# A hybrid attention and conv-MLP block: low halves of the late weights on VectorE alone, and the first conv tap on ScalarE

## The chip, the cores and the metric

The kernel runs on all 8 cores of one Trainium2 chip. Each core computes 256 of the 2048 output positions (and recomputes what it needs of the positions before them); no core talks to another. The metric is the device time in microseconds of the slowest core, the median of several executions.

## The reference

One transformer-like layer over 16 learned meta frames and 2048 frames of width 1024, all in float32. The part after the mixers is the one that is changed here:

```python
h = h + jnp.concatenate([a, p], axis=-1) @ w_out[l]          # a: attention, p: pooling
up = causal_dwconv(rmsnorm(h, norm2_g[l]) @ w_up[l], conv_w[l], conv_b[l])
gate, val = up[..., :D_FF], up[..., D_FF:]                   # D_FF = 2688
h = h + (jax.nn.silu(gate) * val) @ w_down[l]
y = rmsnorm(h, normf_g)
```

`causal_dwconv` is a depthwise convolution of three taps over positions: `y[t] = b + w0 h[t-2] + w1 h[t-1] + w2 h[t]`, per channel.

## The kernel before

Channels lie on the 128 partitions and positions on the free axis. A core works on `QN` = 258 positions in the late stages, its own 256 (`OWN`) and two before them for the convolution.

**Split products.** Every float32 weight tile of 128 x 1024 (512 KB) is loaded into a raw buffer, copied by ScalarE into a rounded "high half" (`split_hi`, type fp32r), and the difference raw - high is the "low half" (`split_lo`). Data tiles are split in the same way. A product then takes three matmuls per block of 128 x 128 (`PASSES`: high x high, high x low, low x high), 24 for a tile of eight blocks.

**The stream of weights.** `STREAM` lists all weight tiles in the order of their use: K, V, Q, pooling weights, eight output tiles (`("out", 0)` to `("out", 7)`), and then the MLP's: gate and value tiles 0 and 1, and from step 2 on gate `j`, value `j`, down `j-2`. `LATE` is the index of the fourth output tile, `("out", 3)`. From there on the raw data go through four buffers (`raw_late`), and the halves through eight pairs of slots (`slot_v`, `slot_k`). The sync queue issues the loads in the order of the stream; a load waits until the low half of the tile four places before it is made, since that frees its raw buffer. `lo_on_vector(i)` says which engine makes the low half of tile `i`: before, from `LATE` on, GpSimd makes most, and VectorE output tiles 4 and 6 and down tiles 2 to 19.

**The output stage.** TensorE makes eight output tiles. For each (`m` = 0..7), VectorE adds the residual (`h2`, L1062), ScalarE copies the scaled sum to `xg.hi` (L769) and squares it (L773), VectorE makes `xg.lo` (L1047) and adds up the squares (L1057). ScalarE makes one weight's high half per pass. TensorE starts the first gate and value tile, sums the squares over partitions (L1315), and VectorE and ScalarE make `rstd` of it.

**The MLP loop.** There are `FT` = 21 steps. In step `j`, TensorE makes gate tile `j`, value tile `j` (L1135, three PSUM banks in turn) and the down product of step `j-2` (L1412), 72 matmuls together. VectorE scales each up tile by `rstd` (L1085, `up_out`), makes the first tap with the bias (L1090, `tap_done`), adds the other two (L1093), multiplies SiLU(gate) by value (L1110, `prod_done`), and makes the low half of the hidden tile (L1098, `hid_lo`). ScalarE makes the SiLU (L786), the hidden high half (L793, `hid_hi`) and the high halves of the weights that are two steps ahead (L599). Each engine runs its queue strictly in the order in which the code is written; semaphores with counts order the engines among themselves. `w_hi` counts the high halves made so far.

Of the kernel before, what the change touches and what calls it, by code (L numbers as in the profile page):

```python
# [18 lines left out]
ALU = mybir.AluOpType  # L19
# [85 lines left out]
def lo_on_vector(i):  # L105

    if i < RESIDENT:
        return i < 2 or i % 2 == 1
    kind, n = STREAM[i]
    return kind == "down" and 2 <= n < FT - 1 or (kind, n) in (("q", 1), ("q", 3), ("out", 4), ("out", 6))  # L110


def lo_count(i):

    return sum(lo_on_vector(j) == lo_on_vector(i) for j in range(i + 1))


# [62 lines left out]
def encoder_block(nc, i_, out):  # L180
    with ExitStack() as ctx:
# [122 lines left out]
        xg_hi, xg_lo, mean2, root2, rstd2 = (sem(n) for n in ("xg_hi", "xg_lo", "mean2", "root2", "rstd2"))  # L304
        up_done, up_out, tap_done = sem("up_done"), sem("up_out"), sem("tap_done")
        conv_done = [sem(f"conv_done{w}") for w in range(2)]
# [13 lines left out]
        def const(name, n=None):  # L320
            c = small[:, SMALL[name]]
            return c if n is None else c[:, n:n + 1]

        def lo_sem(i):
# [109 lines left out]
        def _(pool):  # L434
# [128 lines left out]
            for h in range(3, HEADS):  # L563
                key_lo(h)
                if h in OUT_EARLY:
                    for i in OUT_EARLY[h]:
                        split_lo(i)
                    after(OUT_EARLY[h][-1])
            for i in range(LATE, len(STREAM)):
                if not lo_on_vector(i):  # L570
                    split_lo(i)
            for m in range(KT // 2 - 1):
# [11 lines left out]
        def _(act):  # L584
# [192 lines left out]
            act.wait_ge(mean2, 1)  # L777
            nc.scalar.activation(rstd[:, 0:QN], rstd[:, 0:QN], ACT.Sqrt).then_inc(root2, 1)
            for j in range(FT):
                ahead = [i for i in range(done, min(len(STREAM), AT["gate", j] + AHEAD + 3))]  # L780
                done += len(ahead)
                for i in ahead[:1]:
                    split_hi(i)
                s = j % 2
                act.wait_ge(conv_done[0], j + 1)
                nc.scalar.activation(cv[0][s][:, :], cv[0][s][:, :], ACT.Silu).then_inc(silu_done, 1)  # L786
                for i in ahead[1:]:
                    split_hi(i)
                act.wait_ge(prod_done, j + 1)
                if j >= 2:  # L790

                    act.wait_ge(dn_done, j - 1)
                nc.scalar.activation(hid[s].hi[:, :], cv[1][s][:, :], ACT.Copy).then_inc(hid_hi, 1)  # L793
# [17 lines left out]
        def _(dve):  # L811
# [208 lines left out]
            for h in range(HEADS):  # L1020
                for n in range(NS):
# [11 lines left out]
                    if h == HEADS - 1:  # L1033
# [4 lines left out]
                        if n in (7, 9, 11, 13):  # L1038
                            cat_lows(3 + (n - 7) // 2)
            reciprocals(PAIRS - 1, 0, RECIPS)  # L1040
            normalise(PAIRS - 1)
            cat_lows(KT - 1)
            split_lo(AT["out", 4])

# [15 lines left out]
            for m in range(KT):  # L1060
                dve.wait_ge(out_done, m + 1)
                nc.vector.tensor_tensor(h2[:, m, :], out_ps[m % 3][:, 0:QN], x_own[:, m, :], ALU.add) \  # L1062
                    .then_inc(h2_done, 1)
                dve.wait_ge(h2_done, m + 1)
                xg_lows(m)
                if m == 1:
                    split_lo(AT["out", 6])
                if m >= 2:
                    add_square(m - 1)
            add_square(KT - 1)  # L1070
            dve.wait_ge(stat2_done, 1)
            nc.vector.tensor_scalar(rstd[:, 0:QN], turn_ps[:, 0:QN], 1.0 / D, EPS, ALU.mult, ALU.add).then_inc(mean2, 1)
# [3 lines left out]

            def taps(j, w):

                c0 = SMALL["conv"].start + 4 * (2 * j + w)
                return [small[:, c0 + t:c0 + t + 1] for t in range(4)]  # L1080

            def convolve(j, w):
                u, to, t = 2 * j + w, cv[w][j % 2], taps(j, w)
                dve.wait_ge(up_done, u + 1)
                nc.vector.tensor_tensor(up[w][:, :], up_ps[u % 3][:, 0:QN], rstd[:, 0:QN], ALU.mult).then_inc(up_out, 1)  # L1085
                dve.wait_ge(up_out, u + 1)
                if w == 1 and j >= 2:

                    dve.wait_ge(hid_lo, j - 1)
                nc.vector.tensor_scalar(to[:, :], up[w][:, 2:QN], t[2], t[3], ALU.mult, ALU.add).then_inc(tap_done, 1)  # L1090
                for tap in (1, 0):
                    dve.wait_ge(tap_done, 2 * u + 2 - tap)
                    nc.vector.scalar_tensor_tensor(to[:, :], up[w][:, tap:OWN + tap], t[tap], to[:, :], ALU.mult,  # L1093
# [7 lines left out]
            for j in range(FT):  # L1101
                if j and lo_on_vector(AT["down", j - 1]):
                    split_lo(AT["down", j - 1])
                convolve(j, 0)
                if j:
                    hidden_lo(j - 1)
                convolve(j, 1)
                dve.wait_ge(silu_done, j + 1)
                dve.wait_ge(conv_done[1], j + 1)
                nc.vector.tensor_tensor(cv[1][j % 2][:, :], cv[0][j % 2][:, :], cv[1][j % 2][:, :], ALU.mult) \  # L1110
                    .then_inc(prod_done, 1)
            hidden_lo(FT - 1)
            for m in range(KT // 2):
# [404 lines left out]
```

## Time and profile before

| | us |
|---|---|
| median of 3 runs (lowest to highest) | 638.77 (638.45 to 639.22) |
| span of the profiled execution, slowest core | 652.2 |
| spans of all eight cores | 649.9 to 652.2 |
| TensorE / VectorE / ScalarE / GpSimd busy in the span | 593.3 / 429.6 / 285.2 / 250.6 |

The span goes from the first to the last instruction of one profiled execution; no other time of that execution is given. In rows, PE is TensorE, DVE is VectorE, ACT is ScalarE, POOL is GpSimd, and SPq is the sync queue that issues transfers. "x2" behind a row of an order of time means two like instructions in a row, merged, with the time from the start of the first to the end of the last. Instructions of one engine overlap slightly: the next one can start before the last one's end.

### The profile page before, as it was taken

What the parts mean: (1) busy time and instruction counts of PE and PEld (TensorE: products, weight loads), DVE (VectorE), ACT (ScalarE), POOL (GpSimd) and SP (SyncE); (2) the same over time, 40 slices, a digit from 0 to 9 for tenths busy, and PEclk for the clock granted to TensorE, in tenths of its full rate; (3) what the DMA queues carried; (4) which work ended last, traced back from release to release, by engine and by line L of the source; (5) the groups of instructions that cost most, each with busy time, mean ns of one, the idle gap of its engine ahead of it and who ended that gap; (6) DMA issues with size and microseconds to landing.
All of it is one profiled execution on the core that took longest, in us unless ns stands there. A gap on an engine that the chain in (4) does not pass through costs nothing.

```text
span 652.2 us, 10920 instructions; the slowest of 8 cores (649.9 to 652.2 us)
## 1 busy us (share of the span) xinstructions
PE 593.3 (91%) x4308; PEld 561.8 (86%) x4308; DVE 429.6 (66%) x666; ACT 285.2 (44%) x534; POOL 250.6 (38%) x139
## 2 busy tenths in 40 slices
PE   3799999999999798999999999859999899999974
PEld 3699999999999788788878889859998898898873
DVE  4962242242231686657676653878999999999994
ACT  6613413413415452566575665553334334334324
POOL 5522112202202652945252202646454554554522
PEclk9799999999999977888888889969999999999988
DMA  8420220121200421113111133544444544544501
GB/s 241 159 65 2 65 65 5 61 65 29 101 1 34 130 70 44 33 34 98 32 34 34 36 128 98 194 129 129 130 157 144 185 159 143 183 158 149 179 0 65
DMA packets 22306, 61.52 MB, mean 94 GB/s; under 512 B 1776, under 2 KB 10096, under 8 KB 21616
## 3 DMA queue, kind: packets, MB, share of 16 engines
q1 hardware_dynamic: 22256, 60.83, 30.0%
q8 instruction: 35, 0.57, 0.3%
q14 instruction: 15, 0.12, 0.1%
HBM read 55.54 MB, written 1.05 MB: 87 GB/s over the span
## 4 chain that ended last, share of the span: by engine, by line
PE 53%; DVE 36%; issue 5%; ACT 3%; DMA 3%; DVEq 0%; SPq 0%; ACTq 0%
PE bank L1135 16%; PE bank L1201 15%; DVE cv L1093 11%; PE bank L1284 10%; DVE cv L1090 8%; PE bank L1233 3%; PE bank L1274 3%; PE bank L1275 2%; DVE slot_k_lo L816 2%; DVE up L1085 2%; DVE slot_v_lo L816 2%; DVE cv L1110 2%; DVE hid_lo L1098 2%; PE bank L1412 1%; DMA small<-in_small 1%
## 5 line engine op out<-in xcount | busy, mean ns | idle before, releaser
L1284 PE MATMUL bank<-prob,V 128*65 128x258 f32 (+2 forms) x272 | 92.7, 430 | 1.0 <-ACT sums L675 1.0
L662 ACT ACTIVATE prob<-bank,gate 128x258 f32<-128x258 f32 (+2 forms) x136 | 63.0, 470 | 64.2 <-PE bank L1275 48.0
L439 POOL TENSOR_TENSOR slot_k_lo<-raw_late,slot_k_hi 128x1024 fp32r<-128x1024 f32 x24 | 58.1, 2424 | 84.9 <-ACT slot_k_hi L599 84.9
L1093 DVE SCALAR_TENSOR_TENSOR cv<-up,small,cv 128x256 f32<-128x256 f32 x84 | 79.1, 941 | 3.0
L439 POOL TENSOR_TENSOR slot_v_lo<-raw_late,slot_v_hi 128x1024 fp32r<-128x1024 f32 x24 | 58.1, 2427 | 54.7 <-ACT slot_v_hi L599 54.7
L1135 PE MATMUL bank<-xT_hi,WK_hi 128*128 128x256 f32 (+1 forms) x256 | 74.8, 292 | 4.4 <-DVE xT_lo L824 2.5
L1201 PE MATMUL bank<-WV_hi,xT_hi 128*128 128x260 f32 x272 | 78.2, 288 | 0.0
L1201 PE MATMUL bank<-WV_hi,xT_lo 128*128 128x260 f32 x272 | 77.0, 283 | 0.0
L1201 PE MATMUL bank<-WV_lo,xT_hi 128*128 128x260 f32 x272 | 76.8, 282 | 0.0
L453 POOL TENSOR_TENSOR x_sq<-x_sq 128x1024 f32<-128x1024 f32 (+2 forms) x21 | 31.2, 1486 | 113.5 <-ACT x_sq L607 112.4
L1135 PE MATMUL bank<-xT_lo,WK_hi 128*128 128x256 f32 (+1 forms) x256 | 74.0, 289 | 0.0
L1135 PE MATMUL bank<-xT_hi,WK_lo 128*128 128x256 f32 (+1 forms) x256 | 73.5, 287 | 0.0
L1233 PE MATMUL bank<-Q,K 128*128 128x258 f32 (+2 forms) x136 | 54.2, 400 | 8.2 <-DVE gate L993 5.7
L855 DVE TENSOR_TENSOR K<-bank,rstd 128x256 f32<-128x256 f32 (+1 forms) x32 | 13.6, 424 | 70.3 <-PE bank L1135 70.3
L1274 PE MATMUL bank<-Q,K 128*128 128x258 f32 (+2 forms) x136 | 58.3, 428 | 0.0
L506 POOL TENSOR_TENSOR K<-K 64x2064 fp32r<-64x2064 f32 x8 | 37.2, 4649 | 54.0 <-ACT K L654 53.8
L1135 PE MATMUL bank<-xg_hi,slot_v_hi 128*128 128x258 f32 x176 | 52.9, 301 | 4.0 <-DVE h L1062 4.0
L1135 PEld LDWEIGHTS bank<-xT_hi,WK_hi 128*128 128x128 f32 x256 | 49.8, 194 | 5.8 <-DVE xT_lo L824 3.2
L1090 DVE TENSOR_SCALAR cv<-up,small 128x256 f32<-128x256 f32 x42 | 52.6, 1252 | 1.5
L1135 PE MATMUL bank<-xg_lo,slot_v_hi 128*128 128x258 f32 x176 | 51.5, 293 | 0.0
L1135 PE MATMUL bank<-xg_hi,slot_v_lo 128*128 128x258 f32 x176 | 51.5, 292 | 0.0
L1201 PEld LDWEIGHTS bank<-WV_hi,xT_hi 128*128 128x128 f32 x272 | 51.2, 188 | 0.2
(199 smaller groups left out, 1814.3 us busy)
## 6 DMA issues: line engine op xcount, KB each, us to landing
raw_late<-in_w_gate SPq DMA_DIRECT2D x21, 512.0 KB, 4.4
raw_late<-in_w_value SPq DMA_DIRECT2D x21, 512.0 KB, 4.2
raw_late<-in_w_down SPq DMA_DIRECT2D x21, 512.0 KB, 3.7
x_raw<-in_xb SPq DMA_DIRECT2D x7, 1024.0 KB, 6.1
K<-K SPq DMA_DIRECT2D x8, 516.0 KB, 4.2
raw_late<-in_w_out SPq DMA_DIRECT2D x5, 512.0 KB, 6.7
raw_first<-in_w_v SPq DMA_DIRECT2D x4, 520.0 KB, 13.6
raw<-in_w_q SPq DMA_DIRECT2D x4, 512.0 KB, 6.4
```

Of the source, the lines that this page charges most:

```text
L439: nc.gpsimd.tensor_tensor(w.lo[:, part], raw[raw_slot(i)][:, 0:width(i)], w.hi[:, part].bitcast(F32), ALU.subtract).then_inc(w_lo_pool, 1)
L453: nc.gpsimd.tensor_tensor(x_sq[:, 0:half, 0:n], x_sq[:, 0:half, 0:n], x_sq[:, half:2 * half, 0:n], ALU.add).then_inc(add_done, 1)
L506: nc.gpsimd.tensor_tensor(K1[h % 2][rows, :], K32[rows, h // 2, :], K2[h % 2][rows, :].bitcast(F32), ALU.subtract).then_inc(klo_done, 1)
L662: nc.scalar.activation(prob[s % PROBS][:, c0:QN], score_ps[s % 3][:, c0:QN], ACT.Exp, scale=SCALE, bias=gate[:, n, h:h + 1]).then_inc(exp_ ...
L816: nc.vector.tensor_tensor(w.lo[:, part], raw[raw_slot(i)][:, 0:width(i)], w.hi[:, part].bitcast(F32), ALU.subtract).then_inc(w_lo_dve, 1)
L1090: nc.vector.tensor_scalar(to[:, :], up[w][:, 2:QN], t[2], t[3], ALU.mult, ALU.add).then_inc(tap_done, 1)
L1093: nc.vector.scalar_tensor_tensor(to[:, :], up[w][:, tap:OWN + tap], t[tap], to[:, :], ALU.mult, ALU.add).then_inc(tap_done if tap else con ...
L1135: mm = nc.tensor.matmul(dst, w.part(a)[:, w0 + k * P:w0 + (k + 1) * P], moving(b, k), start=first and x == 0 and y == 0, stop=last and x = ...
L1201: mm = nc.tensor.matmul(v_ps[v % 4][:, 0:VH], xT.part(a)[:, k, f0:f0 + P], WV.part(c)[:, w0:w0 + VH], start=k == 0 and y == 0, stop=k == K ...
L1233: mm = nc.tensor.matmul(ps[:, c0:QN], K2[h % 2][:, k0:k0 + P], Q2[:, h, c0:QN], start=True, stop=True)
L1274: nc.tensor.matmul(ps[:, c0:QN], K2[h % 2][:, k0:k0 + P], Q2[:, h, c0:QN], start=True, stop=False)
L1284: nc.tensor.matmul(o_ps[h % 2][0:VD, c0:QN], V32[:, n, h, :], prob[s % PROBS][:, c0:QN], start=n == 0, stop=True, skip_group_check=True).t ...
```

## The change

From `LATE` on, all low halves are made on VectorE and none on GpSimd. In the output stage they stand at fixed places, one per pass. In the MLP loop, `step_splits(j)` gives the two or three tiles whose halves are made in step `j`; ScalarE and VectorE both go by it. The first tap with its bias becomes an activation on ScalarE, `Identity(scale * x + bias)` with the tap and the bias as per-channel operands, and has a semaphore of its own, `tap_set`.

```diff
@@ lo_on_vector
-    return kind == "down" and 2 <= n < FT - 1 or (kind, n) in (("q", 1), ("q", 3), ("out", 4), ("out", 6))
+    return i >= LATE or (kind, n) in (("q", 1), ("q", 3))
+def step_splits(j):
+    first = AT["gate", 0] + AHEAD if j == 0 else AT["gate", j - 1] + AHEAD + 3
+    return list(range(first, min(len(STREAM), AT["gate", j] + AHEAD + 3)))
@@ GpSimd
-            for i in range(LATE, len(STREAM)):
-                if not lo_on_vector(i):
-                    split_lo(i)
@@ ScalarE
+            def first_tap(j, w):
+                u, t = 2 * j + w, taps(j, w)
+                act.wait_ge(up_out, u + 1)
+                if w == 1 and j >= 2:
+                    act.wait_ge(hid_lo, j - 1)
+                nc.scalar.activation(cv[w][j % 2][:, :], up[w][:, 2:QN], ACT.Identity, scale=t[2], bias=t[3]) \
+                    .then_inc(tap_set, 1)
             for j in range(FT):
-                ahead = [i for i in range(done, min(len(STREAM), AT["gate", j] + AHEAD + 3))]
-                done += len(ahead)
+                ahead = step_splits(j)
+                first_tap(j, 0)
                 for i in ahead[:1]:
                     split_hi(i)
+                first_tap(j, 1)
                 s = j % 2
                 act.wait_ge(conv_done[0], j + 1)
                 nc.scalar.activation(cv[0][s][:, :], cv[0][s][:, :], ACT.Silu).then_inc(silu_done, 1)
...
@@ VectorE, output stage
             reciprocals(PAIRS - 1, 0, RECIPS)
+            split_lo(LATE)
             normalise(PAIRS - 1)
             cat_lows(KT - 1)
-            split_lo(AT["out", 4])
+            split_lo(LATE + 1)
...
                 xg_lows(m)
-                if m == 1:
-                    split_lo(AT["out", 6])
+                split_lo(LATE + 2 + m)
                 if m >= 2:
                     add_square(m - 1)
             add_square(KT - 1)
+            for i in range(LATE + 2 + KT, AT["gate", 0] + AHEAD):
+                split_lo(i)
@@ VectorE, MLP
+            def scale_up(j, w):
+                u = 2 * j + w
+                dve.wait_ge(up_done, u + 1)
+                nc.vector.tensor_tensor(up[w][:, :], up_ps[u % 3][:, 0:QN], rstd[:, 0:QN], ALU.mult).then_inc(up_out, 1)
             def convolve(j, w):
                 u, to, t = 2 * j + w, cv[w][j % 2], taps(j, w)
-                dve.wait_ge(up_done, u + 1)
-                nc.vector.tensor_tensor(up[w][:, :], up_ps[u % 3][:, 0:QN], rstd[:, 0:QN], ALU.mult).then_inc(up_out, 1)
                 dve.wait_ge(up_out, u + 1)
-                if w == 1 and j >= 2:
-                    dve.wait_ge(hid_lo, j - 1)
-                nc.vector.tensor_scalar(to[:, :], up[w][:, 2:QN], t[2], t[3], ALU.mult, ALU.add).then_inc(tap_done, 1)
                 for tap in (1, 0):
-                    dve.wait_ge(tap_done, 2 * u + 2 - tap)
+                    if tap:
+                        dve.wait_ge(tap_set, u + 1)
+                    else:
+                        dve.wait_ge(tap_done, u + 1)
...
             for j in range(FT):
-                if j and lo_on_vector(AT["down", j - 1]):
-                    split_lo(AT["down", j - 1])
+                ahead = step_splits(j)
+                scale_up(j, 0)
+                for i in ahead[:1]:
+                    split_lo(i)
                 convolve(j, 0)
+                scale_up(j, 1)
                 if j:
                     hidden_lo(j - 1)
+                for i in ahead[1:2]:
+                    split_lo(i)
                 convolve(j, 1)
                 dve.wait_ge(silu_done, j + 1)
                 dve.wait_ge(conv_done[1], j + 1)
                 nc.vector.tensor_tensor(cv[1][j % 2][:, :], cv[0][j % 2][:, :], cv[1][j % 2][:, :], ALU.mult) \
                     .then_inc(prod_done, 1)
+                for i in ahead[2:]:
+                    split_lo(i)
```

What stands on VectorE in one step of the loop before (the low half of a down tile, then the gate tile's scaling, first tap and other taps, the hidden low half, and the same for the value tile):

```order
L816 TENSOR_TENSOR slot_k2_lo<-raw_late2,slot_k2_hi 128x1024
L1085 TENSOR_TENSOR up0<-bank1,rstd 128x258
L1090 TENSOR_SCALAR cv00<-up0,small 128x256
L1093 SCALAR_TENSOR_TENSOR cv00<-up0,small,cv00 128x256 x2
L1098 TENSOR_TENSOR hid1_lo<-cv11,hid1_hi 128x256
L1085 TENSOR_TENSOR up1<-bank2,rstd 128x258
L1090 TENSOR_SCALAR cv10<-up1,small 128x256
L1093 SCALAR_TENSOR_TENSOR cv10<-up1,small,cv10 128x256 x2
L1110 TENSOR_TENSOR cv10<-cv00,cv10 128x256
```

And what stands there in one step of the changed kernel, from the scaling of the gate tile on:

```order
L1100 TENSOR_TENSOR up0<-bank2,rstd 128x258
L834 TENSOR_TENSOR slot_v3_lo<-raw_late3,slot_v3_hi 128x1024
L1110 SCALAR_TENSOR_TENSOR cv00<-up0,small,cv00 128x256 x2
L1100 TENSOR_TENSOR up1<-bank0,rstd 128x258
L1115 TENSOR_TENSOR hid1_lo<-cv11,hid1_hi 128x256
L834 TENSOR_TENSOR slot_k0_lo<-raw_late0,slot_k0_hi 128x1024
L1110 SCALAR_TENSOR_TENSOR cv10<-up1,small,cv10 128x256 x2
L1132 TENSOR_TENSOR cv10<-cv00,cv10 128x256
L834 TENSOR_TENSOR slot_k1_lo<-raw_late1,slot_k1_hi 128x1024
```

The first taps (TENSOR_SCALAR) are gone, and three low halves stand in the step, one between each scaling and its two taps, and one behind the product.

On ScalarE, one step before (a SiLU, two high halves, the hidden high half and one more high half):

```order
L786 ACTIVATE cv01<-cv01 128x256
L599 ACTIVATE slot_v1_hi<-raw_late1 128x1024
L599 ACTIVATE slot_v2_hi<-raw_late2 128x1024
L793 ACTIVATE hid1_hi<-cv11 128x256
L599 ACTIVATE slot_v3_hi<-raw_late3 128x1024
```

And one step of the changed kernel (`cv` from `up` is the first tap, `cv` from `cv` the SiLU):

```order
L793 ACTIVATE cv00<-up0,small 128x256
L607 ACTIVATE slot_k3_hi<-raw_late3 128x1024
L793 ACTIVATE cv10<-up1,small 128x256
L804 ACTIVATE cv00<-cv00 128x256
L607 ACTIVATE slot_v0_hi<-raw_late0 128x1024
L607 ACTIVATE slot_v1_hi<-raw_late1 128x1024
L811 ACTIVATE hid0_hi<-cv10 128x256
```

The first high half of a step now stands behind the gate tile's first tap, and the second and third behind the value tile's first tap and the SiLU.

## Rows read from the trace of the kernel before

**Rows 1.** The page: the span, and a transfer with its size and us to landing

```profile
span 652.2 us, 10920 instructions; the slowest of 8 cores (649.9 to 652.2 us)
...
raw_late<-in_w_gate SPq DMA_DIRECT2D x21, 512.0 KB, 4.4
```

**Rows 2.** VectorE in order of time, one step: start us, us, instruction, [idle before]

```profile
544.29 0.42 DVE L1085 TENSOR_TENSOR up<-bank,rstd 128x258 f32<-128x258 f32 x1
544.74 2.51 DVE L1090 TENSOR_SCALAR cv<-up,small 128x256 f32<-128x256 f32 x1
547.29 1.01 DVE L1093 SCALAR_TENSOR_TENSOR cv<-up,small,cv 128x256 f32<-128x256 f32 x2
548.21 0.42 DVE L1098 TENSOR_TENSOR hid_lo<-cv,hid_hi 128x256 fp32r<-128x256 f32 x1
548.55 0.42 DVE L1085 TENSOR_TENSOR up<-bank,rstd 128x258 f32<-128x258 f32 x1
...
549.45 3.01 DVE L1093 SCALAR_TENSOR_TENSOR cv<-up,small,cv 128x256 f32<-128x256 f32 x2
552.57 0.43 DVE L1110 TENSOR_TENSOR cv<-cv 128x256 f32<-128x256 f32 x1
552.91 1.22 DVE L816 TENSOR_TENSOR slot_v_lo<-raw_late,slot_v_hi 128x1024 fp32r<-128x1024 f32 x1
554.04 0.42 DVE L1085 TENSOR_TENSOR up<-bank,rstd 128x258 f32<-128x258 f32 x1
```

**Rows 3.** GpSimd in order of time, the same step

```profile
544.72 2.39 POOL L439 TENSOR_TENSOR slot_k_lo<-raw_late,slot_k_hi 128x1024 fp32r<-128x1024 f32 x1 [2.29 <-ACT slot_k_hi L599]
549.77 2.41 POOL L439 TENSOR_TENSOR slot_k_lo<-raw_late,slot_k_hi 128x1024 fp32r<-128x1024 f32 x1 [2.67 <-ACT slot_k_hi L599]
```

**Rows 4.** A stretch: PE, PEld, DVE, ACT, POOL busy (instructions), granted clock, transfer share, GB/s

```profile
505.00:545.00 40.00, 36.74 (x297) 35.86 (x296) 38.69 (x47) 15.29 (x21) 19.52 (x9) 1.00 0.50 166
```

**Rows 5.** ScalarE and VectorE in order of time, the kernel's beginning

```profile
8.48 1.76 ACT L619 ACTIVATE xT_hi<-x_raw,small 128x272 fp32r<-128x272 f32 x4 [4.13 <-DMA small<-in_small]
...
10.15 1.04 ACT L599 ACTIVATE WK_hi<-raw 128x1024 fp32r<-128x1024 f32 x1
11.22 1.23 DVE L816 TENSOR_TENSOR WK_lo<-raw,WK_hi 128x1024 fp32r<-128x1024 f32 x1 [0.36 <-ACT WK_hi L599]
```

**Rows 6.** Groups by line, ScalarE, from 370 us on: busy us, mean ns, idle before

```profile
L786 ACT ACTIVATE cv<-cv 128x256 f32<-128x256 f32 x21 | 8.8, 417 | 71.4 <-DVE cv L1093 71.4
L769 ACT ACTIVATE xg_hi<-h,small 128x258 fp32r<-128x258 f32 x8 | 4.1, 507 | 13.7 <-DVE h L1062 13.6
...
L786 ACT ACT_TABLE_LOAD x1 | 1.3, 1283 | 0.0
```

**Rows 7.** VectorE in order of time, scaling of the first and the last gate tile

```profile
441.85 0.43 DVE L1085 TENSOR_TENSOR up<-bank,rstd 128x258 f32<-128x258 f32 x1 [2.12 <-PE bank L1135]
...
630.15 0.42 DVE L1085 TENSOR_TENSOR up<-bank,rstd 128x258 f32<-128x258 f32 x1
```

**Rows 8.** VectorE in order of time, the output stage

```profile
406.53 0.43 DVE L1062 TENSOR_TENSOR h<-bank,x_own 128x258 f32<-128x258 f32 x1 [0.39 <-PE bank L1135]
...
415.83 0.49 DVE L1047 SCALAR_TENSOR_TENSOR xg_lo<-h,small,xg_hi 128x258 fp32r<-128x258 f32 x1 [0.65 <-ACT xg_hi L769]
416.24 0.42 DVE L1057 TENSOR_TENSOR sq<-sq 128x258 f32<-128x258 f32 x1
416.58 0.42 DVE L1062 TENSOR_TENSOR h<-bank,x_own 128x258 f32<-128x258 f32 x1
417.64 2.10 DVE L1047 SCALAR_TENSOR_TENSOR xg_lo<-h,small,xg_hi 128x258 fp32r<-128x258 f32 x1 [0.65 <-ACT xg_hi L769]
...
434.76 0.95 DVE L1057 TENSOR_TENSOR sq<-sq 128x258 f32<-128x258 f32 x2
```

**Rows 9.** The chain that ended last: start us, us, what

```profile
435.82 1.20 PE bank L1315 x2
...
632.54 7.34 PE bank L1412 x48
```

More of the change, by code:

```diff
@@ L304, in encoder_block @@
         xg_hi, xg_lo, mean2, root2, rstd2 = (sem(n) for n in ("xg_hi", "xg_lo", "mean2", "root2", "rstd2"))
-        up_done, up_out, tap_done = sem("up_done"), sem("up_out"), sem("tap_done")
+        up_done, up_out, tap_set, tap_done = sem("up_done"), sem("up_out"), sem("tap_set"), sem("tap_done")
         conv_done = [sem(f"conv_done{w}") for w in range(2)]
@@ L322, in const, with taps @@
             return c if n is None else c[:, n:n + 1]
+        def taps(j, w):
+            c0 = SMALL["conv"].start + 4 * (2 * j + w)
+            return [small[:, c0 + t:c0 + t + 1] for t in range(4)]
         def lo_sem(i):
@@ L1075, in _ @@
             dve.wait_ge(rstd2, 1)
-            def taps(j, w):
-                c0 = SMALL["conv"].start + 4 * (2 * j + w)
-                return [small[:, c0 + t:c0 + t + 1] for t in range(4)]
+            def scale_up(j, w):
+                u = 2 * j + w
+                dve.wait_ge(up_done, u + 1)
+                nc.vector.tensor_tensor(up[w][:, :], up_ps[u % 3][:, 0:QN], rstd[:, 0:QN], ALU.mult).then_inc(up_out, 1)
             def convolve(j, w):
                 u, to, t = 2 * j + w, cv[w][j % 2], taps(j, w)
-                dve.wait_ge(up_done, u + 1)
-                nc.vector.tensor_tensor(up[w][:, :], up_ps[u % 3][:, 0:QN], rstd[:, 0:QN], ALU.mult).then_inc(up_out, 1)
                 dve.wait_ge(up_out, u + 1)
-                if w == 1 and j >= 2:
-                    dve.wait_ge(hid_lo, j - 1)
-                nc.vector.tensor_scalar(to[:, :], up[w][:, 2:QN], t[2], t[3], ALU.mult, ALU.add).then_inc(tap_done, 1)
                 for tap in (1, 0):
-                    dve.wait_ge(tap_done, 2 * u + 2 - tap)
+                    if tap:
+                        dve.wait_ge(tap_set, u + 1)
+                    else:
+                        dve.wait_ge(tap_done, u + 1)
                     nc.vector.scalar_tensor_tensor(to[:, :], up[w][:, tap:OWN + tap], t[tap], to[:, :], ALU.mult,
```

## The prediction

> **What bounds the kernel now.** I read the page first, for the span and the engines, then the order of time on VectorE and GpSimd in one step of the MLP loop, then the groups by line, the windows and the chain of waits. The profiled span is 652.2 us [rows 1]. The page gives no other time of that execution; the median of the runs is 638.77 us, 13.4 us below the span, so my sum is a difference on the span, carried over to the median unchanged.
>
> One step of the loop over `j`, from one scaling of a gate tile to the next, is 554.04 - 544.29 = 9.75 us, and VectorE has no idle time in it [rows 2]. Look at equal instructions in it: the pair of multiply-adds (L1093) takes 1.01 us once and 3.01 us the next time, and the first tap (L1090) takes 2.51 us here. Each long one overlaps a GpSimd subtraction of 2.4 us and ends when that one ends: GpSimd 544.72 + 2.39 = 547.11 with a tap that lasts to 547.25, and 549.77 + 2.41 = 552.18 with a pair that lasts to 552.46 [rows 2, 3]. So two instructions in each step give up about 2 us to GpSimd. TensorE is busy 36.74 of 40 us at the granted clock 1.00 (the 2.4 GHz level) and runs 297 matmuls in it, 0.124 us each [rows 4]. The 72 matmuls of a step need 8.9 us. VectorE is the bound by 0.85 us a step, and TensorE is close behind.
>
> **What is removed.** GpSimd's low halves from the fourth output tile on all go, and so do the collisions. VectorE takes over two more subtractions a step (three instead of one, 1.13 us from its start to the next start, 552.91 to 554.04 [rows 2]) and loses the first tap. Counting starts to starts, its own work in a step is then 3 x 1.13 for the low halves, 2 x 0.34 for the scalings, 0.34 for the hidden low half, 0.92 and 1.12 for the pairs (the second with the wait for its result: 1.01 + 0.11) and 0.34 for the product, 6.8 us in all [rows 2]. This is less than TensorE's 8.9, and whoever stops here forecasts a gain.
>
> **What is added.** Two waits between VectorE and ScalarE, with both queues in order. On ScalarE the first tap waits for the scaled tile, and behind it in the queue stand the high half of the next weight, the SiLU and the hidden high half. On VectorE the low half of that weight waits for its high half, and behind it stand the two remaining taps, and so the next scaling. A step thus becomes one chain with nothing beside it:
>
> - scaling 0 to the first tap: 0.45 (544.29 to 544.74, a dependent start [rows 2]);
> - the tap on ScalarE: price below, 0.51 to the next start;
> - high half to low half: 11.22 - 10.15 = 1.07 [rows 5];
> - low half: 1.13; two taps up to the next start 0.92 (547.29 to 548.21 [rows 2]);
> - scaling 1 to its tap 0.45; that tap 0.51; the SiLU 0.417 less an overlap of 0.09, 0.33 [rows 6];
> - high half to low half 1.07; low half 1.13; two taps and the product's start 1.12; product 0.34; third low half 1.13 [rows 2, 5].
>
> That is 0.45 + 0.51 + 1.07 + 1.13 + 0.92 + 0.45 + 0.51 + 0.33 + 1.07 + 1.13 + 1.12 + 0.34 + 1.13 = 10.16 us. The third high half (after the second, some 7 us into the step) and the hidden low half (while VectorE waits for the second high half) are covered; without the cover the hidden half costs 0.34.
>
> No row shows an activation with both a scale and a bias taken from memory. One pointer makes 0.507 us of 0.417 [rows 6], about 0.09, and four such activations start every (10.15 - 8.48) / 4 = 0.42 us, so 0.09 overlaps the next one [rows 5]. I add the 0.09 twice: 0.60 us long, 0.51 from start to start. The bounds are 0.33 (pointers free) and 0.60 (no overlap).
>
> Steps 1, 2 and 19 have two splits and no third low half, so 9.03 us each; step 0 also has the table load of 1.28 us [rows 6] in front of its SiLU, which stands behind the second tap now, 11.44 us. From the first scaling of step 0 to that of step 20: 11.44 + 3 x 9.03 + 16 x 10.16 = 201.1 us. Before it was 630.15 - 441.85 = 188.3 us [rows 7]. **The loop loses 12.8 us.**
>
> **What the output stage gives back.** There VectorE also collides with GpSimd: the same multiply-subtract (L1047) is followed 0.41 us after its start when undisturbed (415.83 to 416.24), and takes 2.10 us at 417.64 [rows 8]. After the change a pass over one tile is residual sum to xg low 1.06 (416.58 to 417.64), xg low 0.41, one weight's low half 1.13, square sum 0.34: 2.94 us, and 2.60 for the passes without a square sum. From the residual sum at 406.53 the last two square sums start after 3 x 2.60 + 5 x 2.94 = 22.5 us, at 429.0, where before they start at 434.76: **5.7 us gained** [rows 8]. A tile of 24 matmuls is 24 x 0.124 = 3.0 us, so TensorE, which is three tiles ahead there, is not late. The first low half (between reciprocals and normalisation) lies in VectorE's wait for the spread sums, and the one behind the square sums under TensorE's 1.20 us at 435.82 [rows 9]. I take the stretch from there to the first scaling (441.85 - 435.82 = 6.03 us) as it is. Much of it are 24 matmuls that took 441.85 - 435.82 - 1.20 = 4.8 us where 0.124 each would be 3.0; if TensorE keeps the high clock, 1.8 us more are gained.
>
> **The end.** In step 20 the tap on ScalarE takes 0.60 + 0.03 - 0.45 more than on VectorE up to the next start, and the hidden low half now stands behind scaling 1 (0.34), so TensorE's last 48 matmuls, 632.54 before [rows 9], start 0.5 us later.
>
> **Transfers** are covered: three 512 KB loads a step on the sync queue wait for low halves. The shortest distance is from a step's second low half, done 7.6 us into the step, to the next step's third high half, 6.3 us into that one: 8.8 us, for a transfer of 4.4 us [rows 1].
>
> **Sum:** -5.7 + 12.8 + 0.5 = +7.6 us on the span of 652.2; on the median 638.8 + 7.6 = **646.4 us**, 1.2% slower. The bounds: a tap at 0.33 takes 20 x 2 x 0.18 = 7.2 us off, one at 0.60 adds 3.6, the clock takes up to 1.8 off. So 637.4 to 650.0.
>
> The Trainium skill weighs against the move of the tap: "ScalarE: Activation LUTs", Rules for kernel authors, has additions and multiplications on VectorE and not on ScalarE. The trace agrees on price: the undisturbed dependent start on VectorE is 0.45, the tap here is put at 0.51 to 0.60. By that rule the tap stays where it is, the high halves no longer queue behind it, and only the low halves move.
>
> **The rivals.**
>
> *TensorE becomes the bound, a gain.* If ScalarE makes its high halves far enough ahead that the low halves never wait, VectorE needs 6.8 us and TensorE 8.9. Then 20 steps are 178 us instead of 188.3, and with the output stage 10.3 + 5.7 = 16 us are gained: 622.8 us. For it speaks all that VectorE's rows show of lost time; against it the order, in which each of the first two high halves stands behind a tap. It decides when both high halves leave the chain: 10.16 less 2 x 1.07 is 8.0. I give it 0.10. It is also where a rule leads: the Trainium skill, "SBUF — State Buffer" (SBUF: two separate sides), says that VectorE and GpSimd share a port pair as an exclusive lock whose loser waits for the whole instruction. The trace agrees (2.51 us where the free one is 0.45), and by the lock alone the change is a gain.
>
> *The two cancel, no change.* With free pointers the loop loses 5.6 us, which the output stage's 5.7 us cover: 638.8 + 0.4, and somewhat below with the clock. For it speaks that no row has the pair of pointers; against it the 0.09 for one. 0.08.
>
> *TensorE's clock falls in each step.* TensorE waits 10.16 - 8.9 = 1.3 us a step for the hidden low half. With the 24 matmuls in 4.8 us as the price at the low level (0.2 each), a step is 14.4 us and 20 steps 288: some 100 us slower. Against it: 3.3 us of idle time in 40 left the clock at 1.00 [rows 4]. 0.02, and out of the range.
>
> **Chances.** The chain: 0.80, with its own range 641 to 650.5. A change of 0.2% (1.3 us) is about what this measurement can tell. Faster: 0.10 from TensorE's bound and 0.02 from the cancelling case with the clock; same: 0.07; slower: the rest, 0.81. The range takes the chain's and most of the cancelling case: 638 to 651.
>
> **What would show it.** Right: in the loop VectorE idles before two low halves a step, released by ScalarE's high half, each multiply-add pair takes 1.0 us, a step 10.2 us; the square sums start near 429; TensorE waits for the hidden low half. Wrong: no idle time on VectorE before low halves and steps of 8.9 us (TensorE's bound); a tap far from 0.6 us; steps that wait on transfers; or a first scaling that isn't earlier than 441.85, if transfers hold the output stage.

## The result, and the profile after

The changed kernel takes 646.71 us (median of 4 runs) against 638.61 us of the kernel before (4 runs): 8.1 us more; the ratio is 1.0123 with a 95% interval of 1.0107 to 1.0139, which is 7.9 us. Forecast were 646.4 us. In some executions a part of the chip ran at a lower granted clock (one of the changed kernel's four, 676.71 us, where the other three took 645.96 to 647.16; the profiled one of the kernel before, with 0.81 through most of attention, where the changed kernel's had 1.00; at least half of those of the first four experiments below, and all of the kernel before beside them): they count in no ratio and no interval, and where no ratio is given, in no time. So the two spans (652.2 and 645.4 us) can't be compared, and neither can starts in them. Lengths of stages behind attention can, and these are used below.

The page of the changed kernel: the span, and busy time of each engine with its share of the span.

```profile
span 645.4 us, 10962 instructions; the slowest of 8 cores (642.3 to 645.4 us)
...
PE 570.9 (88%) x4308; PEld 543.8 (84%) x4308; DVE 377.3 (58%) x672; ACT 307.2 (48%) x576; POOL 132.9 (21%) x91
```

GpSimd's busy time fell from 250.6 to 132.9 us and VectorE's from 429.6 to 377.3, and the kernel is slower all the same. What VectorE has in place of its collisions is seen in one step of the loop over `j`, in order of time (start us, us, instruction, [idle before, and whom it waited for]); the rows answer to [rows 2]. L1100 is the scaling, L834 a low half, L1110 the two taps, L1115 the hidden low half, L1132 the product.

```profile
530.36 0.42 DVE L1100 TENSOR_TENSOR up<-bank,rstd 128x258 f32<-128x258 f32 x1
532.40 1.23 DVE L834 TENSOR_TENSOR slot_k_lo<-raw_late,slot_k_hi 128x1024 fp32r<-128x1024 f32 x1 [1.62 <-ACT slot_k_hi L607]
533.54 1.00 DVE L1110 SCALAR_TENSOR_TENSOR cv<-up,small,cv 128x256 f32<-128x256 f32 x2
534.46 0.42 DVE L1100 TENSOR_TENSOR up<-bank,rstd 128x258 f32<-128x258 f32 x1
534.79 0.41 DVE L1115 TENSOR_TENSOR hid_lo<-cv,hid_hi 128x256 fp32r<-128x256 f32 x1
536.80 1.23 DVE L834 TENSOR_TENSOR slot_k_lo<-raw_late,slot_k_hi 128x1024 fp32r<-128x1024 f32 x1 [1.60 <-ACT slot_k_hi L607]
537.95 1.00 DVE L1110 SCALAR_TENSOR_TENSOR cv<-up,small,cv 128x256 f32<-128x256 f32 x2
539.05 0.42 DVE L1132 TENSOR_TENSOR cv<-cv 128x256 f32<-128x256 f32 x1
539.39 1.22 DVE L834 TENSOR_TENSOR slot_v_lo<-raw_late,slot_v_hi 128x1024 fp32r<-128x1024 f32 x1
540.53 0.42 DVE L1100 TENSOR_TENSOR up<-bank,rstd 128x258 f32<-128x258 f32 x1
```

Each pair of taps takes 1.00 us, none 3.0 any more. But the first low half starts 2.04 us after the scaling and the second 2.01 us after the hidden low half; both times VectorE sat idle for 1.6 us until ScalarE's high half was there. The step is 540.53 - 530.36 = 10.17 us, where it was 9.75 [rows 2]. ScalarE in the same step (L793 is the first tap, L607 a high half, L804 the SiLU, L811 the hidden high half):

```profile
530.82 0.60 ACT L793 ACTIVATE cv<-up,small 128x256 f32<-128x256 f32 x1 [1.05 <-DVE up L1100]
531.32 1.04 ACT L607 ACTIVATE slot_k_hi<-raw_late 128x1024 fp32r<-128x1024 f32 x1
534.91 0.60 ACT L793 ACTIVATE cv<-up,small 128x256 f32<-128x256 f32 x1 [2.55 <-DVE up L1100]
535.42 0.40 ACT L804 ACTIVATE cv<-cv 128x256 f32<-128x256 f32 x1
535.73 1.04 ACT L607 ACTIVATE slot_k_hi<-raw_late 128x1024 fp32r<-128x1024 f32 x1
...
539.51 0.42 ACT L811 ACTIVATE hid_hi<-cv 128x256 fp32r<-128x256 f32 x1 [1.79 <-DVE cv L1132]
```

Read the two together as one line: scaling 530.36, tap 530.82, high half 531.32, low half 532.40, taps 533.54, scaling 534.46, tap 534.91, SiLU 535.42, high half 535.73, low half 536.80, taps 537.95, product 539.05, low half 539.39, scaling 540.53. Each starts when the one before it is done or nearly done. ScalarE itself is idle for 1.05, 2.55 and 1.79 us in the step, each time until VectorE hands it something.

The waits from 480 to 600 us (who waited for whom, us in total, times, longest) and 40 us of the loop by engine (PE, PEld, DVE, ACT, POOL busy with instructions, granted clock, transfer share, GB/s; answers to [rows 4]):

```profile
ACT cv L793 <- DVE up L1100: 43.2, 24, 2.5
DVE slot_v_lo L834 <- ACT slot_v_hi L607: 20.9, 13, 1.6
...
PE bank L1436 <- DVE hid_lo L1115: 15.2, 12, 1.3
```

```profile
500.00:540.00 40.00, 34.92 (x285) 34.20 (x284) 26.44 (x44) 19.11 (x28) 0.00 (x0) 1.00 0.55 150
```

TensorE is now busy 34.92 of 40 us (36.74 before [rows 4]), and waits up to 1.3 us a step for the hidden low half, at an unchanged clock of 1.00.

The output stage, VectorE, answering to [rows 7, 8]: residual sum of the first tile, the last two square sums, first scaling of the loop.

```profile
390.61 0.43 DVE L1081 TENSOR_TENSOR h<-bank,x_own 128x258 f32<-128x258 f32 x1 [0.46 <-PE bank L1159]
...
413.16 0.95 DVE L1076 TENSOR_TENSOR sq<-sq 128x258 f32<-128x258 f32 x2
...
419.36 0.43 DVE L1100 TENSOR_TENSOR up<-bank,rstd 128x258 f32<-128x258 f32 x1 [1.22 <-PE bank L1159]
```

From 390.61 to 413.16 are 22.55 us, where they were 28.23 [rows 8].

### The profile page after: what moved, and what is told of

It is laid out like the page before. It is cut to its first block, busy times and chain, and to the rows that moved or that the text cites. A ratio compares the mean times of both kernels' runs of the same rounds, so it can differ in the third digit from the quotient of the medians.

```text
span 645.4 us, 10962 instructions; the slowest of 8 cores (642.3 to 645.4 us)
## 1 busy us (share of the span) xinstructions
PE 570.9 (88%) x4308; PEld 543.8 (84%) x4308; DVE 377.3 (58%) x672; ACT 307.2 (48%) x576; POOL 132.9 (21%) x91
## 3 DMA queue, kind: packets, MB, share of 16 engines
HBM read 55.54 MB, written 1.05 MB: 88 GB/s over the span
## 4 chain that ended last, share of the span: by engine, by line
PE 51%; DVE 22%; issue 13%; ACT 10%; DMA 2%; DVEq 0%; SPq 0%; ACTq 0%; POOL 0%; POOLq 0%
PE bank L1159 17%; PE bank L1225 15%; PE bank L1308 8%; DVE cv L1110 6%; ACT slot_k_hi L607 3%; ACT slot_v_hi L607 3%; DVE slot_v_lo L834 3%; PE bank L1257 2%; PE bank L1298 2%; PE bank L1299 2%; DVE slot_k_lo L834 2%; DVE up L1100 2%; DMA x_raw<-in_x 1%; DVE cv L1132 1%; ACT cv L804 1%
## 5 line engine op out<-in xcount | busy, mean ns | idle before, releaser
L1308 PE MATMUL bank<-prob,V 128*65 128x258 f32 (+2 forms) x272 | 79.1, 374 | 1.8 <-ACT sums L683 1.8
L834 DVE TENSOR_TENSOR slot_k_lo<-raw_late,slot_k_hi 128x1024 fp32r<-128x1024 f32 x36 | 44.0, 1223 | 33.8 <-ACT slot_k_hi L607 33.8
L793 ACT ACTIVATE cv<-up,small 128x256 f32<-128x256 f32 x42 | 25.3, 601 | 73.8 <-DVE up L1100 73.8
L834 DVE TENSOR_TENSOR slot_v_lo<-raw_late,slot_v_hi 128x1024 fp32r<-128x1024 f32 x32 | 39.1, 1223 | 32.3 <-ACT slot_v_hi L607 32.3
L582 POOL TENSOR_TENSOR cat<-cat 128x256 f32<-128x256 f32 x3 | 1.9, 636 | 270.1 <-ACT cat L821 270.0
L1257 PE MATMUL bank<-Q,K 128*128 128x258 f32 (+2 forms) x136 | 49.0, 363 | 8.9 <-DVE gate L1011 5.6
L1159 PE MATMUL bank<-xg_hi,slot_v_hi 128*128 128x258 f32 x176 | 50.9, 289 | 2.3 <-DVE h L1081 2.3
L1298 PE MATMUL bank<-Q,K 128*128 128x258 f32 (+2 forms) x136 | 52.2, 384 | 0.0
L1225 PEld LDWEIGHTS bank<-WV_lo,xT_hi 128*128 128x128 f32 x272 | 51.2, 188 | 0.2
L1225 PEld LDWEIGHTS bank<-WV_hi,xT_lo 128*128 128x128 f32 x272 | 51.2, 188 | 0.0
L1159 PE MATMUL bank<-xg_lo,slot_v_hi 128*128 128x258 f32 x176 | 50.2, 285 | 0.0
```

The costliest lines, as they stand in the source:

```text
L793: nc.scalar.activation(cv[w][j % 2][:, :], up[w][:, 2:QN], ACT.Identity, scale=t[2], bias=t[3]) \
L834: nc.vector.tensor_tensor(w.lo[:, part], raw[raw_slot(i)][:, 0:width(i)], w.hi[:, part].bitcast(F32), ALU.subtract).then_inc(w_lo_dve, 1)
L1159: mm = nc.tensor.matmul(dst, w.part(a)[:, w0 + k * P:w0 + (k + 1) * P], moving(b, k), start=first and x == 0 and y == 0, stop=last and x = ...
L1225: mm = nc.tensor.matmul(v_ps[v % 4][:, 0:VH], xT.part(a)[:, k, f0:f0 + P], WV.part(c)[:, w0:w0 + VH], start=k == 0 and y == 0, stop=k == K ...
L1257: mm = nc.tensor.matmul(ps[:, c0:QN], K2[h % 2][:, k0:k0 + P], Q2[:, h, c0:QN], start=True, stop=True)
L1298: nc.tensor.matmul(ps[:, c0:QN], K2[h % 2][:, k0:k0 + P], Q2[:, h, c0:QN], start=True, stop=False)
```

## The experiments

Two explanations were open beside the predicted chain (A): that three low halves a step are more than VectorE can bear (B), and that the tap's price on ScalarE is what is paid (C). For the first four (ScalarE's order turned round, which the texts below call e2_high_first, one high half moved, the tap back on VectorE and the tap with constants) there is no time of the kernel before from their chip that can be used; they are compared with 638.6 and 646.7 us from the first comparison, and so carry no interval. The first of them ran again beside the kernel before on another chip.

### ScalarE's order turned round

```diff
 ahead = step_splits(j)
+for i in ahead[:1]:
+    split_hi(i)
 first_tap(j, 0)
-for i in ahead[:1]:
+for i in ahead[1:2]:
     split_hi(i)
 first_tap(j, 1)
 ...
-for i in ahead[1:]:
+for i in ahead[2:]:
     split_hi(i)
```

> The changed kernel with only ScalarE's order turned round: in each step the first high half stands ahead of the gate tile's tap and the second ahead of the value tile's tap. All instructions are the same. Theory A: the low halves don't wait, VectorE needs 6.8 us a step, TensorE's 8.6 to 8.9 us are the bound: 619 to 624 us. Rival B (VectorE's load): nothing changes, 646.7 us. Rival C (the tap's price): nothing changes, 646.7 us.

Measured: 611.3 and 611.4 us. The same instructions in another order on one engine are worth 35 us, and 27 us under the kernel before. VectorE in one step, in order of time, and 40 us by engine:

```profile
533.67 0.43 DVE L1102 TENSOR_TENSOR up<-bank,rstd 128x258 f32<-128x258 f32 x1 [1.30 <-PE bank L1161]
534.02 1.22 DVE L836 TENSOR_TENSOR slot_k_lo<-raw_late,slot_k_hi 128x1024 fp32r<-128x1024 f32 x1
...
536.57 0.43 DVE L1102 TENSOR_TENSOR up<-bank,rstd 128x258 f32<-128x258 f32 x1 [0.42 <-PE bank L1161]
536.91 0.42 DVE L1117 TENSOR_TENSOR hid_lo<-cv,hid_hi 128x256 fp32r<-128x256 f32 x1
537.24 1.22 DVE L836 TENSOR_TENSOR slot_v_lo<-raw_late,slot_v_hi 128x1024 fp32r<-128x1024 f32 x1
```

```profile
500.00:540.00 40.00, 40.00 (x335) 40.00 (x334) 31.83 (x54) 22.08 (x34) 0.00 (x0) 1.00 0.58 183
```

The low halves (L836) follow their scalings (L1102) without a wait, and VectorE now waits for TensorE instead, which is busy in all of the 40 us. B and C both said that nothing would change; they fall. A put the time 8 to 13 us too high: it took all 20 steps at TensorE's 8.7 us, but in the first steps there is no down product or TensorE is still ahead; the first five are 5.6 to 8.0 us long, the full ones 8.67 (533.67 to 542.34), and from the first to the last gate scaling it is 165.0 us and not 175.

The same kernel ran again beside the last experiment below:

> The kernel of e2_high_first once more, beside the next one on the same chip. 611 us, 27 us under the kernel before.

Measured: 611.5 us against 638.35, ratio 0.9579 (0.9562 to 0.9596).

### One high half moved

```diff
-first_tap(j, 0)
 for i in ahead[:1]:
     split_hi(i)
+first_tap(j, 0)
 first_tap(j, 1)
```

> The changed kernel with only the first high half of each step put ahead of the gate tile's tap; the second stays behind the value tile's tap and the SiLU. Theory A: the wait of 1.62 us before the first low half goes and the one before the second stays: 10.17 - 1.62 = 8.55 us a step, just under TensorE's 8.6 to 8.9 us, so 619 to 626 us, as much as with both. If each waiting low half had its price on TensorE's side instead, half of the gain: 633 us. Rivals B and C: nothing changes.

Measured: 614.3 and 614.8 us. VectorE in order of time:

```profile
533.24 0.42 DVE L1100 TENSOR_TENSOR up<-bank,rstd 128x258 f32<-128x258 f32 x1
533.63 1.23 DVE L834 TENSOR_TENSOR slot_k_lo<-raw_late,slot_k_hi 128x1024 fp32r<-128x1024 f32 x1
...
538.04 1.23 DVE L834 TENSOR_TENSOR slot_k_lo<-raw_late,slot_k_hi 128x1024 fp32r<-128x1024 f32 x1 [1.60 <-ACT slot_k_hi L607]
```

The first low half (533.63) has no wait left and the second still has its 1.60 us; VectorE's step (533.24 to the next gate scaling at 541.76) is 8.52 us, the forecast 8.55. TensorE doesn't keep up with that: its down products start at 538.51 and 547.18, 8.67 us apart, as with both waits gone, and it falls 0.15 us a step behind VectorE. So the waits are separate links, each worth its own length until TensorE binds, and with one of them gone it binds already. It is again faster than said, for the same first steps; these are longer than with both waits gone (9.9, 7.4, 8.5 and 9.7 us, where they were 7.3, 5.6, 6.8 and 8.0).

### The tap back on VectorE

```diff
-first_tap(j, 0)
 for i in ahead[:1]:
     split_hi(i)
-first_tap(j, 1)
 ... VectorE, convolve
+nc.vector.tensor_scalar(to[:, :], up[w][:, 2:QN], t[2], t[3], ALU.mult, ALU.add).then_inc(tap_set, 1)
```

> The changed kernel with the first tap back on VectorE, so that only the low halves have moved. Theory A (the chain: ScalarE's high halves stand behind the taps and VectorE's low halves wait for them): the high halves no longer wait for a scaled tile, VectorE's own work is 6.8 + 2 x 0.45 = 7.7 us a step, one wait before the second low half (some 0.8 us, behind the SiLU) makes it 8.5, TensorE's 72 matmuls (8.6 to 8.9 us) become the bound: 20 steps near 175 instead of 201 us, so 619 to 624 us. Rival B (three low halves are too much for VectorE beside the rest): one more instruction in each half step makes it 11 us a step, 660 us or more. Rival C (the price of the tap on ScalarE): 2 x 0.18 us a step come back, 639 us.

Measured: 615.6 us, in one execution. VectorE's steps are 8.58 us, under 8.6, and TensorE's down products start 8.67 us apart here too. VectorE, the stretch with the one wait (L1116 hidden low half, L832 low half):

```profile
548.47 0.41 DVE L1116 TENSOR_TENSOR hid_lo<-cv,hid_hi 128x256 fp32r<-128x256 f32 x1
549.65 1.22 DVE L832 TENSOR_TENSOR slot_k_lo<-raw_late,slot_k_hi 128x1024 fp32r<-128x1024 f32 x1 [0.77 <-ACT slot_k_hi L607]
```

The wait of 0.77 us behind the SiLU is the forecast's 0.8. VectorE has more work than in the change and the kernel is 31 us faster, so B is out once more. The move of the low halves alone would have been a gain; the tap harmed by standing ahead of the high halves.

### A tap with constants

```diff
-ACT.Identity, scale=t[2], bias=t[3])
+ACT.Identity, scale=0.5, bias=0.0)
```

> The changed kernel with constants in place of the tap's two per-channel operands (scale 0.5, bias 0), so the first tap is not the reference's; order and waits are the same. Theory A: the tap takes 0.42 us instead of 0.60, each step loses two times 0.18 us, 9.8 us a step, 7.2 us less in all: 639.5 us. Rival B: the chain is not through the tap and nothing changes, 646.7. Rival C: the loop comes back to what it was or below, 634 us or less.

Measured: 639.4 us (one execution), 7.3 less than the change; the steps are 9.80 us, and the loop is 194.1 us instead of 201.4. ScalarE's taps, group by line (count, busy us, mean ns, idle before), and then the same in the changed kernel:

```profile
L793 ACT ACTIVATE cv<-up 128x256 f32<-128x256 f32 x33 | 13.8, 419 | 56.5 <-DVE up L1100 56.5
```

```profile
L793 ACT ACTIVATE cv<-up,small 128x256 f32<-128x256 f32 x34 | 20.5, 602 | 59.1 <-DVE up L1100 59.1
```

Two per-channel operands make 0.602 us of 0.419, about 0.09 each; the price that no row of the kernel before showed is as it was put. C gets its 7 us, no more.

### The tap alone, on the kernel before

```diff
+def first_tap(j, w): ...
+first_tap(j, 0)
 for i in ahead[:1]:
     split_hi(i)
+first_tap(j, 1)
 ... VectorE: scale_up(j, 0), convolve(j, 0), scale_up(j, 1), hidden_lo(j - 1), convolve(j, 1), as in the change
```

> The kernel before with only the first taps moved to ScalarE (behind them the high half, as in the change); the low halves stay where they were, most on GpSimd. Theory A: VectorE waits for no high half here, it loses 2 x 0.45 us a step and gets two hand-overs; what stays is the collisions of its two-input instructions with GpSimd. With at most two blocked ones of 2 us a step: 6.8 - 2 x 1.13 + 0.5 + 4 = 9.0 us, not above TensorE's 8.7 by much: 620 to 632 us from 638.6. Rival C (the move of the tap is what costs): two times 0.6 + 0.03 - 0.45 more a step, 7 us slower, 646 us.

Measured: 633.39 us against 638.02, ratio 0.9920 (0.9904 to 0.9936). VectorE (L1105 taps, L1110 hidden low half), and GpSimd's two subtractions:

```profile
533.85 1.00 DVE L1105 SCALAR_TENSOR_TENSOR cv<-up,small,cv 128x256 f32<-128x256 f32 x2 [0.74 <-ACT cv L789]
...
535.11 2.35 DVE L1110 TENSOR_TENSOR hid_lo<-cv,hid_hi 128x256 fp32r<-128x256 f32 x1
537.39 3.12 DVE L1105 SCALAR_TENSOR_TENSOR cv<-up,small,cv 128x256 f32<-128x256 f32 x2
```

```profile
534.78 4.93 POOL L444 TENSOR_TENSOR slot_v_lo<-raw_late,slot_v_hi 128x1024 fp32r<-128x1024 f32 x2 [4.46 <-ACT slot_v_hi L604]
```

A gain, and not C's loss. It is 1.4 us outside what was said: the step is 9.4 us and not 9.0. The two blocked instructions are there (2.35 for the hidden low half's 0.42, and a pair in 3.12), but the gate tile's taps alone wait 0.74 us for ScalarE, where the sum had put 0.5 for both hand-overs. One thing moves here beside the taps: the hidden low half stands behind the value tile's scaling, as in the change, and meets GpSimd there.

### The output stage alone

```diff
-return kind == "down" and 2 <= n < FT - 1 or (kind, n) in (("q", 1), ("q", 3), ("out", 4), ("out", 6))
+return LATE <= i < AT["gate", 0] + AHEAD or kind == "down" and 2 <= n < FT - 1 or (kind, n) in (("q", 1), ("q", 3))
 ...
-                if m == 1:
-                    split_lo(AT["out", 6])
+                split_lo(LATE + 2 + m)
 ... and the other places of the change in the output stage
```

> The kernel before with only the low halves of the output stage (eleven tiles, up to the second down... the ones ahead of the MLP loop) on VectorE at the places of the change; the loop is the one before. Theory A: the output stage's 5.7 us alone, from residual sum to the last square sum 22.6 us instead of 28.2, the loop as it was: 632.9 us from 638.6. If the gain in the output stage is given back in the loop, whose first steps start earlier against the same transfers: 636 to 638.6 us.

Measured: 632.18 us against 638.02, 5.8 less, ratio 0.9910 (0.9892 to 0.9928). The stage is 22.55 us from first residual sum to last square sums, the loop 188.2 as before. The term of 5.7 us stands by itself.

### GpSimd busy with nothing

```diff
 ... GpSimd; spare[0] and spare[1] are tiles that are no longer needed
+for n, i in enumerate(i for i in range(AT["gate", 0] + AHEAD, len(STREAM)) if STREAM[i][0] != "down"):
+    pool.wait_ge(w_hi, i + 1)
+    pool.wait_ge(spare_done, n)
+    nc.gpsimd.tensor_tensor(spare[0], spare[1].bitcast(F32), spare[1].bitcast(F32), ALU.subtract) \
+        .then_inc(spare_done, 1)
```

> The kernel of e2_high_first (all low halves on VectorE, high halves ahead of the taps) with 42 idle subtractions of 128 x 1024 on GpSimd, at the moments at which it made low halves before; nothing waits for them, their result isn't used. If collisions by themselves lengthen VectorE's instructions (theory A): two or more blocked ones of up to 2 us a step, VectorE needs 6.8 + 4 us, above TensorE's 8.7: steps of 9.5 to 11 us, 630 to 655 us instead of 611. If VectorE's long instructions before were waits for data: steps stay at 8.7 us and the time at 611.

Measured: 635.2 us, 24 above the same kernel without the idle work (0.9953 of the kernel before beside it, 0.9935 to 0.9970, where e2_again had 0.9579); the steps are 9.98 us. (There are 36 such subtractions, one for each gate and value tile split in the loop, and not 42.) VectorE and GpSimd in order of time (L844 low half, L1120 taps):

```profile
536.36 1.23 DVE L844 TENSOR_TENSOR slot_v_lo<-raw_late,slot_v_hi 128x1024 fp32r<-128x1024 f32 x1
537.50 4.16 DVE L1120 SCALAR_TENSOR_TENSOR cv<-up,small,cv 128x256 f32<-128x256 f32 x2
```

```profile
529.51 1.89 POOL L586 TENSOR_TENSOR dd_lo<-dd_hi 128x1024 fp32r<-128x1024 f32 x1
536.41 4.97 POOL L586 TENSOR_TENSOR dd_lo<-dd_hi 128x1024 fp32r<-128x1024 f32 x2 [5.00 <-ACT slot_v_hi L615]
```

Nobody waits for GpSimd's result, and VectorE's pair of taps takes 4.16 us instead of 1.00; it ends at 541.66, GpSimd's two at 541.38. So collisions alone make instructions as long as those of the kernel before; no wait for data is needed to explain them.

### Lighter passes in the output stage

```diff
-                split_lo(LATE + 2 + m)
+                if m < KT - 2:
+                    split_lo(LATE + 2 + m)
 ...
+            split_lo(LATE + KT)          # ahead of the wait for the square sums
+            split_lo(LATE + KT + 1)      # ahead of the wait for the root
+                if j == 0:
+                    split_lo(LATE + KT + 2)   # behind the first scaling
```

This is the version that the experiments point to: e2_high_first with this edit.

> e2_high_first with three low halves taken out of the output stage's last two passes and its end, and put where VectorE waits for the square sums, for the root and for the next scaled tile. VectorE's passes bound that stage (2.94 us each, TensorE's tile 2.9): the last square sums come 2 x 1.13 = 2.3 us earlier, and the scaling of the first gate tile by as much if TensorE follows: 609 us. If TensorE is the one that is late there, nothing changes.

Measured: 608.10 us against 638.35, ratio 0.9523 (0.9506 to 0.9540), 3.4 us under the same kernel without the edit. VectorE in order of time (L1083 residual sum, L1068 xg low, L1078 square sums, L1103 scaling):

```profile
390.53 0.43 DVE L1083 TENSOR_TENSOR h<-bank,x_own 128x258 f32<-128x258 f32 x1 [0.47 <-PE bank L1164]
...
411.33 0.49 DVE L1068 SCALAR_TENSOR_TENSOR xg_lo<-h,small,xg_hi 128x258 fp32r<-128x258 f32 x1 [1.56 <-ACT xg_hi L777]
411.73 0.95 DVE L1078 TENSOR_TENSOR sq<-sq 128x258 f32<-128x258 f32 x2
...
417.00 0.43 DVE L1103 TENSOR_TENSOR up<-bank,rstd 128x258 f32<-128x258 f32 x1
```

From the first residual sum to the last square sums it is 21.2 us, 1.4 less and not 2.3: in the last pass VectorE waits 1.56 us for ScalarE's copy. The first scaling comes 26.5 us after the first residual sum, where it was 28.8 in the changed kernel, 2.3 earlier, as forecast; but in the traces of the two runs without the edit it is 28.8 and 30.1, so one execution tells this term only to about 1 us.

## Why the prediction was right

**The bound before** was named rightly: the collisions with GpSimd lengthen VectorE's instructions (GpSimd busy with nothing brings them back), and without them and without new waits TensorE binds at 8.67 us a step (ScalarE's order turned round), where 8.9 were worked out. One reading was loose: the tap's 2.51 us were set beside 0.45, which is the time to the next start; with nothing in its way the tap itself lasts 0.41 us, in the kernel before and with the tap back on VectorE.

**The chain.** 10.16 us a step were worked out and 10.17 measured, link by link: 0.46 to the tap (0.45), 0.50 for it (0.51), 1.08 to the low half (1.07), 1.14 (1.13), 0.92 (0.92), 0.45 (0.45), 0.51 (0.51), 0.31 for the SiLU (0.33), 1.07, 1.15 (1.13), 1.10 (1.12), 0.34, 1.14 (1.13). Steps without a third low half are 9.03 us, as said; step 0 is 11.60 and not 11.44. The loop is 620.73 - 419.36 = 201.4 us, 13.1 more than the 188.3 before [rows 7], forecast 12.8. Transfers stayed covered, as said: from 425 to 600 us ScalarE's high halves wait for none. VectorE's scaling of the last gate tile in the changed kernel:

```profile
620.73 0.42 DVE L1100 TENSOR_TENSOR up<-bank,rstd 128x258 f32<-128x258 f32 x1
```

**The output stage** gave back 28.23 - 22.55 = 5.7 us, as forecast, and 5.8 us between medians when its low halves alone were moved. In the trace of the tap alone, whose output stage is the one before, it takes 27.36 us, so this term varies by up to 0.9 us between executions. The stretch behind it, taken as it was, is 6.20 us from the last square sums to the first scaling instead of 434.76 to 441.85, 7.09 [rows 7, 8]: half of the 1.8 us that the clock might give. It isn't shown to be the change's. With ScalarE's order turned round the stretch is 6.22 us in the trace of the first run and 7.33 in that of the second, with the same code:

```profile
413.65 0.95 DVE L1078 TENSOR_TENSOR sq<-sq 128x258 f32<-128x258 f32 x2
...
420.98 0.43 DVE L1102 TENSOR_TENSOR up<-bank,rstd 128x258 f32<-128x258 f32 x1 [2.35 <-PE bank L1161]
```

The granted clock stays low for longer in the second: 22 of the 27 weight matmuls there last 0.42 us, against 16 in the first.

**The end** was forecast at 0.5 us. From the last scaling to the last 48 matmuls it is 623.70 - 620.73 = 2.97 us, 0.6 more than before (632.54 - 630.15 [rows 7, 9]), as said. But from the last scaling to the end of the span it is 24.7 us instead of 22.1, 2.6 more. The chain shows 30 matmuls in 6.19 us there,

```profile
623.70 6.19 PE bank L1436 x30
```

and the windows show why (us, TensorE's busy time, granted clock, transfers):

```profile
622.00:624.00 2.00, 0.30 (x1) 0.56 0.00 0
...
628.00:630.00 2.00, 2.00 (x15) 0.74 0.03 8
```

TensorE had been idle for 3.9 us before them, the clock was at 0.50 (the 1.2 GHz level) for the next 5 us, and 24 of the 48 matmuls start 0.21 us apart. All 48 take 8.3 us, where they took 7.34 [rows 9]: 1.0 more. The clock fell at this place in the kernel before as well, where TensorE had been idle for 3.5 us:

```profile
632.00:634.00 2.00, 1.46 (x7) 0.55 0.00 0
```

There only 14 of the 48 start 0.21 us apart. But that loop and the same 3.5 us can also end as the changed kernel does; in the trace of the output stage alone the 48 take 8.51 us:

```profile
609.01 8.51 PE bank L1414 x48
```

So this 1.0 us isn't shown to be the change's. Nor is the last 1.0, which lies behind the start of the last normalisation: from there to the end it is 7.6 us, 6.6 before, and 6.6 to 7.3 in the traces of the experiments. Its cause stays open.

**The sum** of the parts that the runs tie to the change is -5.7 + 13.1 + 0.6 = +8.0 us, against +8.1 between the medians (+7.9 by the ratio); the forecast was +7.6. With the -0.9 behind the output stage and the +2.0 at the end, the two profiled executions give +9.1. The mechanism and the two large terms were right, 5.7 for 5.7 and 13.1 for 12.8; that 646.4 came within 0.3 us of 646.7 owes something to chance, since single stages vary by about 1 us from execution to execution.

**Of the rivals**, TensorE as the bound was the right mechanism for another order of the same instructions, at a wrong price: 622.8 us were given and 611.4 came. The loop was put at 178 us and took 165.0: the first five steps are 9.5 us shorter than five of 8.9, and the others 8.67 each. Free pointers are refuted by the tap with constants. The falling clock in each step didn't come: 1.3 us of idle time a step left it at 1.00.

**What the Trainium skill's rules were worth.** The Trainium skill ("ScalarE: Activation LUTs", Rules for kernel authors) has multiplications and additions on VectorE. The trace agrees in this order of the code: with the tap back there the kernel takes 615.6 us. With ScalarE's high halves first, the tap on ScalarE does no harm: 611.4 us, 4 less. Which engine is the better one for the tap isn't shown by that, for with the tap on VectorE the second high half still stood behind the SiLU; both high halves first and the tap on VectorE was not run. The Trainium skill ("SBUF — State Buffer", SBUF: two separate sides) says that VectorE and GpSimd lock each other out of a port pair that they share. The kernel with idle work on GpSimd bears that out (4.16 us for a pair of 1.00), but the lock alone did not decide the sign.

## What to carry to other kernels

Busy time that falls on three engines is no gain when the work is handed to and fro between two of them in order: write down one step as a line of starts, and see whether anything stands beside it. Before moving an instruction to an engine that has time, look at what stands behind it in that engine's queue; here work that needed nothing (a weight's high half) stood behind work that waited (a tap), and changing the two places was worth 35 us. Take a bound for all steps only after looking at the first and the last ones.

## What the runs showed of the hardware

The blocking goes both ways, and in these rows each instruction waits for one of the other engine. The idle subtraction takes GpSimd 1.89 us where VectorE lets it (529.51 above). The first of the two from 536.41 on, where a low half of VectorE had just started (536.36, until 537.59), takes 2.93 us and ends at 539.34; the second lasts from 539.48 to 541.38, 1.90 us. VectorE's pair of taps of 4.16 us, taken apart, is

```profile
537.50 2.12 DVE L1120 SCALAR_TENSOR_TENSOR cv<-up,small,cv 128x256 f32<-128x256 f32 x1
...
539.65 2.00 DVE L1120 SCALAR_TENSOR_TENSOR cv<-up,small,cv 128x256 f32<-128x256 f32 x1
```

The first tap ends 0.3 us behind GpSimd's first subtraction and the second 0.3 us behind its second. So the 4.16 us are two collisions, each worth 1.5 to 1.6 us over the 0.49 us of a free tap.

A second per-channel operand of a ScalarE activation costs as much as the first, about 0.09 us (0.602 against 0.419 us for both).
